# Another order of attention steps: transposed key blocks in twos, inner scores after the second query block

**Profiler page.** One profiled execution on the slowest core, in us unless ns is written; L12 is line 12 of the kernel. 1 busy time (PEld: TensorE's weight loads), 2 busy tenths in 40 slices (PEclk: granted clock), 3 DMA queues, 4 the chain that ended last, 5 costly groups with the idle time before them and its releaser, 6 DMA issues. The chain is left out here.

```text
span 639.4 us, 10432 instructions
## 1 busy us (share of the span) xinstructions
PE 605.0 (95%) x4213; PEld 487.3 (76%) x4213; DVE 300.1 (47%) x588; ACT 145.8 (23%) x300; POOL 70.3 (11%) x74
## 2 busy tenths in 40 slices
PE   5999999999998999899999999999988999999974
PEld 5999777789985665699999999988868755555431
DVE  5434452544427778534344555455468222222237
ACT  4101011210046345710002121221120322222222
POOL 0101400300032000000000000000000323321115
PEclk9999999999999999999999999999988999999998
DMA  9535211345506617223334420299479699999765
GB/s 350 222 97 163 71 67 67 103 159 196 155 2 198 187 51 241 67 71 96 132 102 163 131 68 3 97 342 418 158 309 368 205 410 413 414 416 417 315 241 218
DMA packets 46239, 126.38 MB, mean 198 GB/s; under 512 B 6162, under 2 KB 19602, under 8 KB 41970
## 3 DMA queue, kind: packets, MB, share of 16 engines
q1 hardware_dynamic: 40240, 113.96, 48.9%
q0 software_dynamic: 4608, 8.92, 3.9%
q10 hardware_dynamic: 1346, 2.86, 1.2%
HBM read 115.96 MB, written 17.43 MB: 209 GB/s over the span
## 5 line engine op out<-in xcount | busy, mean ns | idle before, releaser
L747 PE MATMUL ps<-xa_hi,w_hi 128*128 128x272 f32 x496 | 143.8, 290 | 0.9 <-DVE o_parts L1816 0.9
L749 PE MATMUL ps<-xa_hi,w_lo 128*128 128x272 f32 x496 | 143.3, 289 | 0.0
L748 PE MATMUL ps<-xa_lo,w_hi 128*128 128x272 f32 x496 | 142.9, 288 | 0.0
L1626 DVE CAST w_hi<-w_ring 128x1024 fp32r<-128x1024 f32 x49 | 35.1, 716 | 139.6 <-PE ps L749 66.3
L747 PEld LDWEIGHTS ps<-xa_hi,w_hi 128*128 128x128 f32 x496 | 93.5, 189 | 2.0 <-issue 2.0
L748 PEld LDWEIGHTS ps<-xa_lo,w_hi 128*128 128x128 f32 x496 | 93.5, 188 | 0.0
L749 PEld LDWEIGHTS ps<-xa_hi,w_lo 128*128 128x128 f32 x496 | 93.4, 188 | 0.0
L1628 DVE TENSOR_TENSOR w_lo<-w_ring,w_hi 128x1024 fp32r<-128x1024 f32 x49 | 61.7, 1259 | 1.7
L1170 PE MATMUL ps<-arena,work 128*64 128x256 f32 x416 | 51.2, 382 | 0.3 <-ACT work L1453 0.3
L1565 POOL DMA_INDIRECT work<-x_rows,idx_i x12 | 12.3, 1027 | 322.6 <-DVE idx_i L2035 295.4
L1170 PEld LDWEIGHTS ps<-arena,work 128*64 128x64 f32 x416 | 30.9, 137 | 14.0 <-ACT work L1453 0.5
(11 more groups left out here) (310 smaller groups left out, 987.3 us busy)
## 6 DMA issues: line engine op xcount, KB each, us to landing
w_ring<-w_tiles SPq DMA_DIRECT2D x52, 512.0 KB, 3.7
arena<-experts SPq DMA_DIRECT2D x26, 1024.0 KB, 14.4
arena<-experts SPq DMA_DIRECT2D x26, 512.0 KB, 17.8
arena<-kT_pool SPq DMA_DIRECT2D x16, 256.0 KB, 3.2
out<-arena SPq DMA_DIRECT2D x4, 1024.0 KB, 6.4
arena<-v_pool SPq DMA_DIRECT2D x16, 256.0 KB, 3.0
arena<-token_rows SPq DMA_DIRECT2D x8, 512.0 KB, 6.9
arena<-w_out SPq DMA_DIRECT2D x5, 512.0 KB, 4.5
```

The costliest lines, as they stand in the source:

```text
L747: mm(out, w_hi[b][:, w], x_hi[:, k_x, cols], start=start, stop=False)
L748: mm(out, w_hi[b][:, w], x_lo[:, k_x, cols], start=False, stop=False)
L749: return mm(out, w_lo[b][:, w], x_hi[:, k_x, cols], start=False, stop=stop)
L1626: v.tensor_copy(w_hi[b][:], w_ring[:, j, :]).then_inc(s_hi, 1)
```

**Old kernel.**

- profiled execution's own time / span: 642.83 us median of 3 runs / 639.4 us span
- TensorE matmul busy: 605.0 us (95%)
- VectorE busy: 300.1 us (47%)
- ScalarE busy: 145.8 us (23%)
- stage of the change: about 185.6 to 271.6 us of the span
- TensorE busy, 200 to 280 us: 9.47, 9.17, 9.89, 8.78, 9.87, 9.07, 8.51, 9.06 us of each 10
- granted TensorE clock in that stretch: 1.00

**Computes.**

```python
# retention, per head, chunks of 128
scores = jnp.einsum('bhid,bhjd->bhij', q, k) * decay      # steps "inner" (sample), ("ret", h)
inner = jnp.einsum('bhij,bhjv->bhiv', scores, v)          # "reto"
cross = jnp.einsum('bhid,bhdv->bhiv', q_dec, state)       # "cross" (sample), in "reto" for the prompt
new_state = state * g_L + jnp.einsum('bhjd,bhjv->bhdv', k_dec, v)   # "skv" (sample), "rets"
# attention, queries in blocks of 128
l = q k^T * scale - slopes * dist                         # S ("moba", p, u, qb), S ("samp", g)
p = jax.nn.softmax(l, axis=-1)                            # probs, inversion R
o = p v                                                   # transposed blocks T, "pv", "sampv"
```

**Change tried.** The steps are the same; their order in the list is another. Each head's four transposed key blocks come two and two with another step between them; the inner scores come after the second query block of the first pair; `rets` steps stand apart from their `ret`; `reto` of heads 0 to 2 comes later; the last `sel` comes before the last two transposed blocks and before the norm. TensorE's wait for the last projected query tile moves to the third S step.

```diff
-        ORDER = ([("S", ("inner",))] + moba(0) + [("S", ("samp", 0))] + O("cross", 0) + inv(0) + skv(0)
-                 + [("R", ("samp", 0))] + turned_head(0, 0) + ret(0) + turned_head(0, 1)
-                 + moba(1) + O("pv", 0) + [("T", ("samp", 0))] + inv(1) + O("reto", 0) + O("sampv", 0) + ret(1)
-                 + turned_head(1, 0) + O("reto", 1) + turned_head(1, 1) + O("sel", 0)
-                 + moba(2) + O("pv", 1) + [("S", ("samp", 1))] + inv(2) + O("cross", 1) + ret(2) + [("R", ("samp", 1))]
-                 + skv(1) + turned_head(2, 0) + O("reto", 2) + turned_head(2, 1)
-                 + moba(3) + ret(3) + O("pv", 2) + [("T", ("samp", 1))] + inv(3) + O("reto", 3)
-                 + [("V", (0,))] + O("sampv", 1) + [("W", (0,))] + turned_head(3, 0) + turned_head(3, 1)
-                 + [("N", ("std",)), ("N", ("rows",)), ("V", (1,)), ("W", (1,))] + O("sel", 1) + [("G", (0,))]
+        def qb(p, q):
+            return [("S", ("moba", p, u, q)) for u in range(2)]
+
+        def turn(p, u, *kbs):
+            return [("T", ("moba", p, u, kb)) for kb in kbs]
+
+        def step(*jb):
+            return [("S", jb)]
+
+        ORDER = (qb(0, 0) + qb(0, 1) + step("inner") + qb(0, 2) + qb(0, 3) + [("B", (1,))]
+                 + step("samp", 0) + O("cross", 0) + inv(0) + skv(0) + [("R", ("samp", 0))]
+                 + O("rets", 0) + turn(0, 0, 0, 1) + step("ret", 0) + turn(0, 0, 2, 3)
+                 + turn(0, 1, 0, 1) + [("T", ("samp", 0))] + turn(0, 1, 2, 3)
+                 + moba(1) + O("pv", 0) + inv(1) + O("sampv", 0)
+                 + turn(1, 0, 0, 1) + O("reto", 0) + turn(1, 0, 2, 3) + step("ret", 1)
+                 + turn(1, 1, 0, 1) + O("rets", 1) + turn(1, 1, 2, 3) + O("sel", 0)
+                 + moba(2) + O("pv", 1) + O("reto", 1) + step("samp", 1) + inv(2) + O("cross", 1)
+                 + turn(2, 0, 0, 1) + step("ret", 2) + turn(2, 0, 2, 3) + [("R", ("samp", 1))] + skv(1)
+                 + turn(2, 1, 0, 1) + O("rets", 2) + turn(2, 1, 2, 3)
+                 + moba(3) + O("pv", 2) + step("ret", 3) + O("rets", 3) + [("T", ("samp", 1))] + inv(3) + O("reto", 2)
+                 + O("sampv", 1) + turn(3, 0, 0, 1) + O("reto", 3) + turn(3, 0, 2, 3)
+                 + [("V", (0,)), ("W", (0,))] + turn(3, 1, 0, 1) + O("sel", 1) + turn(3, 1, 2, 3)
+                 + [("N", ("std",)), ("N", ("rows",)), ("V", (1,)), ("W", (1,))] + [("G", (0,))]
                  + [("X", (t,)) for t in range(TT)] + O("pv", 3) + [("G", (1,))])
...
-            pe.wait_ge(s_pev, 2 + 16)
+            pe.wait_ge(s_pev, 2 + 15)
...
+                if k == 2:
+                    pe.wait_ge(s_pev, 2 + 16)
```

More of the change, by code:

```diff
@@ L429, in moba @@
             return [("S", ("moba", p, u, qb)) for qb in range(4) for u in range(2)] + [("B", (p + 1,))]
[L431 to L435, removed]
         def O(*jb):
@@ L444, in skv @@
             return [("S", ("skv", g, h)) for h in range(RH)]
-        def turned_head(p, u):
-            return [("T", ("moba", p, u, kb)) for kb in range(4)]
-        ORDER = ([("S", ("inner",))] + moba(0) + [("S", ("samp", 0))] + O("cross", 0) + inv(0) + skv(0)
-                 + [("R", ("samp", 0))] + turned_head(0, 0) + ret(0) + turned_head(0, 1)
-                 + moba(1) + O("pv", 0) + [("T", ("samp", 0))] + inv(1) + O("reto", 0) + O("sampv", 0) + ret(1)
-                 + turned_head(1, 0) + O("reto", 1) + turned_head(1, 1) + O("sel", 0)
-                 + moba(2) + O("pv", 1) + [("S", ("samp", 1))] + inv(2) + O("cross", 1) + ret(2) + [("R", ("samp", 1))]
-                 + skv(1) + turned_head(2, 0) + O("reto", 2) + turned_head(2, 1)
-                 + moba(3) + ret(3) + O("pv", 2) + [("T", ("samp", 1))] + inv(3) + O("reto", 3)
-                 + [("V", (0,))] + O("sampv", 1) + [("W", (0,))] + turned_head(3, 0) + turned_head(3, 1)
-                 + [("N", ("std",)), ("N", ("rows",)), ("V", (1,)), ("W", (1,))] + O("sel", 1) + [("G", (0,))]
+        def qb(p, q):
+            return [("S", ("moba", p, u, q)) for u in range(2)]
```

**After the run.** Run time went up by 0.56%.

The changed kernel took 646.03 us (median of 10 runs, 643.51 to 650.39), the kernel before 642.82 us (median of 10). The ratio is 1.0056 with a 95% interval of 1.0036 to 1.0076: slower by half a per cent, 3.2 us. The profiled execution of the changed kernel took 649.42 us (span 647.6), one of its longer ones; the profiled one of before had a span of 639.4.

A forecast was written before the change was run, and what follows sets the result against it. TensorE was taken to bound the stage: about 1.2 us net gain, against a 2.7 us stand and a norm 2 us later less 1 from `sel`, gave 0.5 to 1 us slower, 643.2 us, range 640.9 to 645.0.

The forecast's parts named there:

- the path of the loss: Sync queue: head 2's `rets` ends near 238.1 instead of 235.44, so the value pages land near 250.2 instead of 247.6.
- the stand: TensorE at the product needing the second group's value pages: wants them near 247.5, waits about 2.7 us.
- what follows the stand: TensorE behind its wait for the value pages: only the wait's about 2.7 us was counted, no slower clock.
- the gain of the order: TensorE up to the fourth pair's scores: 2.7 us of ScalarE waits and 1.3 us for `sel` removed; net about 1.2 us.
- the case in which the stand vanishes: `rets` 2 ready sooner or pages landing faster, removed waits counting in full: 640.3 us; faster by over 0.3% had chance 0.22.
- The new waits for the divided rows: TensorE at the first transposes of pairs 1 and 2, waiting for VectorE: an estimated 0.7 and 1.1 us.
- the norm and the early `sel`: End of the stage: the norm starts about 2 us later, of which the early `sel` gives 1 back.

**Why the prediction was wrong.**

**The main cause, as measured.** The new order moves the step `rets` of head 2 (the new retention state) behind the sample state steps. The sync engine, whose fixed order was left alone, stores that head's state and only then issues the eight value pages of the second sample group, so they come later. The product that needs them, `sampv(1)`, then keeps TensorE standing 3.6 to 3.75 us, and TensorE goes on at half its clock. With the pages issued ahead of that store, and nothing else, the changed kernel took 640.7 instead of 646.03 us (the kernel before, measured beside each: 642.57 and 642.82); with `rets` of head 2 put back early, and the sync engine's order left alone, 640.18 instead of 645.42 us on the same chip. The kernel before with only its pages late took 649.84 instead of 642.57 us.

**Right: the path of the loss.** The prediction said that `rets` of head 2 would delay the pages and that TensorE would stand for them. It put the end of the step at 238.1 us, the landing at 250.2 and TensorE's need at 247.5. Measured in two traces of the changed kernel: 239.4 and 237.5 for the step, 251.4 and 249.7 for the product's start, and 247.8 and 245.9 for the moment at which TensorE was ready.

**Too small, but not decisive: the stand.** It was priced at 2.7 us and was 3.6 and 3.75 us. In the first trace the pages came 1.2 us later than reckoned and TensorE 0.3 us later; in the second the pages came 0.5 us earlier and TensorE 1.6 us earlier. One more microsecond of stand alone would have made 644.2 us, still inside the predicted range of 640.9 to 645.0.

**Failed: what follows the stand.** The prediction counted a stand at its own length. It had no term for TensorE's clock. The granted clock fell to half at the stand in all three traces with one (two of the changed kernel, one of the kernel before with late pages; about 7, 3.4 and 17 us long), and stayed at 1.00 there in all four without one (the kernel before, and the changed kernel with the pages ahead of the store, with these and `ret(0)` later, and with `rets` put back). It cost 3.1 us in one trace of the changed kernel and 1.5 us in the other, read from the product's start to the first gate: 11.8 and 10.2 us against 8.7 with the pages moved. This is the step that put the time above the range: 5.2 to 5.3 us went with the late pages, where the prediction had 2.7 for them, and the time was 646.03 instead of 643.2 us.

**Right in sum, wrong in its terms: the gain of the order.** The prediction gave 640.3 us for the case in which the stand vanishes; with the pages moved the kernel took 640.7 us, with `rets` put back 640.18. Part of that is luck. It counted 0.36 us of wait for ScalarE saved in each of eight heads, 2.7 us. Nine such waits were recorded before and three are still there with the pages moved, but each of the four heads of pairs 1 and 2 gains 0.7 to 0.8 us: the transposed blocks of one head of pair 1 held TensorE for 1.13 instead of 1.90 us. The new waits for the divided rows were estimated at 0.7 and 1.1 us and were 0.9 and 1.0. Not seen was the wait ahead of `ret(0)`, which grew from 0.55 to 1.5 us, as TensorE now comes there before VectorE has finished the first sample state step.

**Right in sum, wrong in its terms: the norm and the early `sel`.** The norm was to start 2 us later and the early `sel` to give 1 back, 1 us more behind the product. With the pages moved it is 0.9 us more: from the product's start to the second gate 22.2 us (246.71 to 268.92), against 21.3 before (250.23 to 271.55). But 0.8 of it lies ahead of the first gate, as `reto(3)` now stands behind the product too, and the early `sel` gave nothing back. From the first gate's start to the second's it was 13.45 us before (258.10 to 271.55) and 13.55 us with the pages moved (255.37 to 268.92): the wait for the `sel` copy went, and waits for the norm's rows took its place. The prediction's own sum, 0.5 to 1 us at the end of the stage on top of 642.83, also makes 643.3 to 643.8 us and not 643.2.

**Rivals that fell.** That the new waits for VectorE and the later norm make the kernel slow: they are all still in the changed kernel with the pages moved, which is 0.34% faster than before. That the loss needs the new order: the old order shows it as well once its pages are late.

**What to carry to other kernels.**

When steps are put in another order, look for the queues that are not part of the list: a sync engine that waits in turn for a step also holds back every load behind that wait, and the slack of the first such load (here 2.6 us, against 3.9 us of delay and an earlier need) decides. Put a load that someone waits for ahead of a store that nobody waits for. And price a stand of TensorE of some microseconds at more than its length, with what the work behind it takes at half clock: here 3.6 to 3.75 us of stand came with 1.5 to 3.1 us of slower work. A short wait repeated in every head can cost more than its recorded idle, too: read it from the start of the first block to the start of the next step (here 0.77 us for 0.36 recorded). Why the rest came with it was not shown.

**What the runs showed of the hardware.**

- The length of the half clock at a stand of nearly the same size (3.61, 3.75, 3.85 us) was about 7, 3.4 and 17 us. It began 0.8 and 0.3 us after the product behind the stand had started, and in the third case 1.5 us before, while TensorE still stood. From 255 to 270 us of that trace the granted clock was 0.50 throughout, with TensorE recorded busy for 14.14 of the 15 us.
- That fits the spread of the changed kernel's times (643.51 to 650.39 us, against 642.01 to 644.37 before): its three longest executions had a mean granted clock of 0.974 to 0.978 over the span, its two shortest 0.987. It is not shown to be all of the spread, as every trace, that of the kernel before too, has half clock between 470 and 510 us as well (mean clock there 0.83 to 0.91).
- Half clock also came without such a stand. In the first trace of the changed kernel it lay at 201 to 204.5 us, behind the wait of 1.5 us; three other traces had the same wait and kept 1.00. In the kernel before with late pages it lay at about 237 to 240.5 us, where no wait ahead of it was longer than 0.63 us; the kernel before had the same waits at the same places (0.63 and 0.36 us) and kept 1.00:

```profile
236.00:238.00 2.00, 1.64 (x9) 1.26 (x8) 1.87 (x4) 1.51 (x4) 0.00 (x0) 0.77 0.12 33
238.00:240.00 2.00, 2.00 (x12) 2.00 (x11) 0.00 (x0) 0.00 (x0) 0.00 (x0) 0.50 0.00 0
```

What set it off there stays open.
